# Loading four weight tiles together by parts of the contraction, and summing own squares on ScalarE and VectorE

## The chip, the cores and the metric

The kernel runs on the 8 NeuronCores of one Trainium2 chip. Each core computes its own tokens and nothing is exchanged between cores. The metric is the device time of one execution in microseconds, that of the slowest core. It was 421.28 us in the median of three runs (420.38 to 421.74).

## The reference, cut to what matters

One encoder layer in float32 over two sequences, 2,048 and 1,024 tokens wide 1,024. Half of the channels are mixed by a Fourier transform over sequence and channels, half by centred means of four window widths; then an output projection, a SwiGLU feed-forward part and norms.

```python
h = rmsnorm(x, norm1_g)
z = h @ w_in
za = z[..., :A_WIDTH].reshape(b, s, A_HEADS, A_HEAD_DIM)
zb = z[..., A_WIDTH:].reshape(b, s, B_GROUPS, B_GROUP_DIM)
ya = fourier_mix(za, w_fourier).reshape(b, s, A_WIDTH)
yb = pool_mix(zb, w_pool, pool_scale).reshape(b, s, B_WIDTH)
x = x + jnp.concatenate([ya, yb], axis=-1) @ w_out
h = rmsnorm(x, norm2_g)
x = x + (jax.nn.silu(h @ w_gate) * (h @ w_up)) @ w_down
```

## The kernel before

**Tiles.** A core owns 6 blocks of 64 tokens (384 in all). For the pooled half it takes 8 more tokens on each side of a block, so 480 columns: `xt` holds them transposed, 8 k-steps of 128 channels by 480. Every product is made of three matmuls (`three`, L877 to L881): each operand is split into a rounded high part and the rest, ScalarE rounds (Copy into float32r), VectorE subtracts to get the rest, and PE multiplies high by high, high by rest and rest by high into one PSUM bank. Weights come as tiles of 128 by 1,024 (512 KB) through four slots `w_raw`, `w_hi`, `w_lo`.

**The head.** The first work is z for the four pooled groups: tiles 0 to 3 of w_in times xt, widths 396, 408, 432 and 480 columns. Tiles 0 to 2 (`HALVED`) come in halves of 512 columns, that is four k-steps each. SP issues, in this order: first half of tile 0, xt part 0, first halves of tiles 1 and 2, xt parts 1 and 2, second half of 0, xt part 3, second halves of 1 and 2, xt part 4 (L371 to L381), then tile 3 whole, and from there the chunks of x with their tables. The xt parts hold 1, 1, 2, 2 and 2 k-steps. ScalarE (L560 to L578) and VectorE (L731 to L748) have the rounding and the rests written out by hand in the same order. PE (L893 to L915) runs 17 warm-up matmuls on a tile of ones, then for each k-step groups 0 to 2, then all eight k-steps of group 3.

**The own norm.** The pooled half needs 1/rms of the core's own columns (`own_rstd`). xt is squared in place: five k-steps by ScalarE (L558), three by GpSimd into `own_sq` (L424), which adds them up in `own_sum` with two pairs that VectorE has added (L754). PE sums over partitions with a tile of ones into bank 4 (L915, "the own sum"). VectorE reads that into `own_var` (L760), ScalarE takes the root after the second batch of tables, and VectorE makes own_rstd in four pieces, one behind each of the table batches 1 to 4 (L765).

**The Fourier products.** 24 chunks of x (128 tokens by 1,024 channels) are multiplied with a table of 130 columns, eight matmuls a chunk (L927), into the eight banks; the first chunk of a pass takes its banks in `FIRST_ORDER`. The table of a chunk is first scaled by the tokens' 1/rms: ScalarE squares the chunk (L528) and takes the root of two chunks at a time (L535), VectorE scales their tables (`variance`, `scale_tables`, L698 to L715). PE waits for `tab_scaled` of the batch; in chunk 0 it also waits until ScalarE has copied the pooled banks 0 to 3 to `zb` (L540), and for own_var ahead of bank 4. Fourteen slots hold x; the last three lie over xt_raw, so SP waits for the own sum ahead of the twelfth chunk (L391).

GpSimd then does the pooling proper, and later small products of the feed-forward part. Behind the Fourier products come the projections, the output product and the feed-forward part, all on PE.

Of the kernel before, what the change touches and what calls it, by code (L numbers as in the profile page):

```python
# [23 lines left out]
F32 = mybir.dt.float32  # L24
F32R = mybir.dt.float32r
# [3 lines left out]
P = 128  # L29
# [63 lines left out]
FIRST_ORDER = (7, 0, 1, 2, 5, 6, 4, 3)  # L93
# [11 lines left out]
HALVED = 3  # L105
FIRST, SECOND = slice(0, D // 2), slice(D // 2, D)
# [3 lines left out]
W_BEFORE_CHUNK = {0: (3,)}  # L110
# [9 lines left out]
WARM_UP = 17  # L120
OWN_ON_GPSIMD, OWN_ADDED_ON_VECTOR = 3, 2
# [49 lines left out]
def encoder(nc, xt, xown, x, table, shares, gains, eye, chan, wf, wp, w_in, w_out, w_gate, w_up, w_down, out):  # L171
    with ExitStack() as ctx:
# [18 lines left out]
        w_raw = [sb(f"w_raw{i}", [P, D]) for i in range(RAW)]  # L191
        w_hi = [sb(f"w_hi{i}", [P, D], F32R) for i in range(SPLIT)]
        w_lo = [sb(f"w_lo{i}", [P, D], F32R) for i in range(SPLIT)]
# [24 lines left out]
        own_sq, own_sum = (sb(f"own_{n}", [P, WIDE], at=window_at + 4 * WIDE * i) for i, n in enumerate(("sq", "sum")))  # L218
# [76 lines left out]
        def pool_gain(g):  # L295
# [17 lines left out]
        first_loaded = [sem(f"first_loaded{i}") for i in range(HALVED)]  # L313
        first_hi_done, first_ready = sem("first_hi_done"), sem("first_ready")
        eps_made = sem("eps_made")
        roots_warm, own_squared, own_pairs = sem("roots_warm"), sem("own_squared"), sem("own_pairs")
        ones_made, own_sq_chain, own_sum_made, own_norm = (
            sem("ones_made"), sem("own_sq_chain"), sem("own_sum_made"), sem("own_norm"))
# [32 lines left out]
        OWN_STEPS = 2 * OWN_ON_GPSIMD - 1 + OWN_ADDED_ON_VECTOR + 1  # L351

        with nc.Block() as block:
            @block.sync
            def _(sp):
# [9 lines left out]
                def load_first(i):  # L365
                    sp.dma_start(w_raw[i][:, FIRST], source(i)[:, FIRST]).then_inc(first_loaded[i], DMA)  # L366

                def load_second(i):
                    sp.dma_start(w_raw[i][:, SECOND], source(i)[:, SECOND]).then_inc(w_loaded[i], DMA)
# [12 lines left out]
                for j in range(CHUNKS):  # L382
# [7 lines left out]
                    if j == X_RAW - X_OVER_XT:  # L390
                        sp.wait_ge(own_sq_chain, OWN_STEPS)  # L391
# [25 lines left out]
            def _(pool):  # L417

                pool.wait_ge(xt_ready, KT - 2)
                for k in range(OWN_ON_GPSIMD):  # L420
                    into = own_sq if k else own_sum
                    if k:
                        pool.wait_ge(own_sq_chain, 2 * k - 1)
                    pool.tensor_tensor(into[:, :], xt_raw[:, k, :], xt_raw[:, k, :], ALU.mult).then_inc(own_sq_chain, 1)  # L424
                    if k:
                        pool.wait_ge(own_sq_chain, 2 * k)
                        pool.tensor_tensor(own_sum[:, :], own_sum[:, :], own_sq[:, :], ALU.add).then_inc(own_sq_chain, 1)
                for n, k in enumerate((KT - 1, OWN_ON_GPSIMD, OWN_ON_GPSIMD + 1)):
                    if k == KT - 1:
                        pool.wait_ge(own_squared, KT - OWN_ON_GPSIMD)  # L430
                    else:
                        pool.wait_ge(own_pairs, 1)
                    pool.wait_ge(own_sq_chain, 2 * OWN_ON_GPSIMD - 1 + n)
                    pool.tensor_tensor(own_sum[:, :], own_sum[:, :], xt_raw[:, k, :], ALU.add).then_inc(own_sq_chain, 1)
# [75 lines left out]
            def _(act):  # L510
# [56 lines left out]
                for k in range(1, 4):  # L567
                    round_xt(k)
# [539 lines left out]
```

## Time and profile before

| | before |
|---|---|
| time, median of 3 runs | 421.28 us (420.38 to 421.74) |
| time of the profiled execution | 420.73 us |
| its span, slowest core (5) | 418.9 us |
| spans of the eight cores | 417.9 to 418.9 us |
| mean granted clock of PE, by core | 0.991 (core 6), 0.995 to 0.999 (others) |
| PE busy | 407.6 us (97%) |
| VectorE busy | 224.3 us (54%) |
| ScalarE busy | 180.0 us (43%) |
| GpSimd busy | 93.3 us (22%) |
| moved by DMA | 62.97 MB, mean 150 GB/s |

Times count from the start of the span of the core that is read, core 5 unless another is named. "PE" are the matmuls, "PEld" the weight loads; a matmul's end is modelled, so start to start is the better measure. A float32 matmul without a split shows as two records. In brackets behind a row stands how long the engine was idle before it and what released it.

### The profile page before, as it was taken

The page shows a single profiled execution, that of the slowest core. Times are in us where ns is not written, and L with a number is a line of the kernel's source. Part 1 is how long each engine was busy: PE and PEld are TensorE (multiplying, and loading weights), DVE is VectorE, ACT ScalarE, POOL GpSimd, SP SyncE. Part 2 cuts the span into 40 slices and gives each one's busy share as a digit, 9 for nine tenths or more (in the row PEclk, how much of TensorE's full clock was granted, in tenths as well). Part 3 has the DMA queues.
Part 4 walks back from the last instruction along what each step waited for, and adds up shares of the span by engine and source line. Part 5 has one row for each costly group of instructions (what it writes and reads, how often), then busy time and mean ns, then how long its engine had stood idle before and what let it go on. Part 6 is the DMA issues. An engine that isn't in the chain of part 4 may idle for free.

```text
span 418.9 us, 6109 instructions; the slowest of 8 cores (417.9 to 418.9 us)
## 1 busy us (share of the span) xinstructions
PE 407.6 (97%) x2466; PEld 400.9 (96%) x2466; DVE 224.3 (54%) x343; ACT 180.0 (43%) x269; POOL 93.3 (22%) x98
## 2 busy tenths in 40 slices
PE   7899999999999999999999999999999999999993
PEld 6689999999999999999999999999999999999992
DVE  3788877887498566545354545444543332333203
ACT  4688674945343244443434343434333333232401
POOL 0360698000298010100100110011000011101201
PEclk9999999999999999999999999999999999999999
DMA  7999999363064234543434342434343444342003
GB/s 178 305 317 325 322 330 324 128 201 101 18 186 152 100 101 152 152 137 115 143 109 147 105 150 101 151 101 152 92 135 107 133 138 132 103 132 86 2 0 150
DMA packets 19755, 62.97 MB, mean 150 GB/s; under 512 B 2320, under 2 KB 4496, under 8 KB 19600
## 3 DMA queue, kind: packets, MB, share of 16 engines
q1 hardware_dynamic: 19584, 62.58, 47.6%
q8 instruction: 19, 0.31, 0.3%
q14 instruction: 8, 0.07, 0.0%
q10 hardware_dynamic: 144, 0.01, 0.0%
HBM read 61.01 MB, written 1.57 MB: 149 GB/s over the span
## 4 chain that ended last, share of the span: by engine, by line
PE 93%; DMA 3%; DVE 1%; SPq 1%; ACT 1%; issue 0%; POOL 0%; POOLq 0%; ACTq 0%
PE bank L879 27%; PE bank L880 27%; PE bank L881 27%; PE bank L927 10%; DMA w_raw<-in_w_in 3%; DVE w_lo L729 1%; SPq L363 0%; PE bank L959 0%; PE bank L1042 0%; DVE w_lo L680 0%; DVE n_lo L831 0%; SPq L366 0%; PE bank L1031 0%; ACT w_hi L518 0%; POOL y_out L507 0%
## 5 line engine op out<-in xcount | busy, mean ns | idle before, releaser
L680 DVE TENSOR_TENSOR w_lo<-w_raw,w_hi 128x1024 fp32r<-128x1024 f32 (+1 forms) x81 | 99.9, 1235 | 128.8 <-ACT w_hi L518 128.8
L518 ACT ACTIVATE w_hi<-w_raw 128x1024 fp32r<-128x1024 f32 (+1 forms) x81 | 83.9, 1037 | 84.4 <-PE bank L881 83.3
L879 PE MATMUL bank<-n_hi,w_hi 128*128 128x384 f32 x352 | 118.0, 335 | 0.3 <-DVE n_lo L831 0.3
L881 PE MATMUL bank<-n_hi,w_lo 128*128 128x384 f32 x352 | 117.6, 334 | 0.0
L880 PE MATMUL bank<-n_lo,w_hi 128*128 128x384 f32 x352 | 117.6, 334 | 0.0
L879 PEld LDWEIGHTS bank<-n_hi,w_hi 128*128 128x128 f32 x352 | 66.1, 188 | 0.7 <-DVE n_lo L831 0.6
L880 PEld LDWEIGHTS bank<-n_lo,w_hi 128*128 128x128 f32 x352 | 66.1, 188 | 0.1
L881 PEld LDWEIGHTS bank<-n_hi,w_lo 128*128 128x128 f32 x352 | 66.1, 188 | 0.0
L881 PE MATMUL bank<-h_hi,w_lo 128*128 128x384 f32 x176 | 58.8, 334 | 0.0
L879 PE MATMUL bank<-h_hi,w_hi 128*128 128x384 f32 x176 | 58.8, 334 | 0.0
L880 PE MATMUL bank<-h_lo,w_hi 128*128 128x384 f32 x176 | 58.8, 334 | 0.0
L499 POOL TENSOR_TENSOR silu_r<-silu,rstd 128x384 f32<-128x384 f32 x22 | 22.3, 1012 | 158.4 <-ACT silu L653 158.4
L927 PEld LDWEIGHTS bank<-tab,x_raw 128*128 128x128 f32 x384 | 43.1, 191 | 0.6 <-issue 0.4
L927 PE MATMUL bank<-tab,x_raw 128*128 128x130 f32 x384 | 43.3, 275 | 0.0
L879 PEld LDWEIGHTS bank<-h_hi,w_hi 128*128 128x128 f32 x176 | 33.0, 188 | 0.0
L880 PEld LDWEIGHTS bank<-h_lo,w_hi 128*128 128x128 f32 x176 | 33.0, 188 | 0.0
L881 PEld LDWEIGHTS bank<-h_hi,w_lo 128*128 128x128 f32 x176 | 33.0, 188 | 0.0
L653 ACT ACTIVATE silu<-gate_in 128x384 f32<-128x384 f32 x22 | 11.6, 525 | 40.4 <-DVE gate_in L845 40.4
L486 POOL TENSOR_TENSOR sq<-res 128x384 f32<-128x384 f32 x13 | 15.7, 1207 | 59.2 <-DVE res L862 55.9
L656 ACT ACTIVATE h_hi<-prod 128x384 fp32r<-128x384 f32 x22 | 11.6, 526 | 38.7 <-DVE prod L851 38.7
L528 ACT ACTIVATE junk<-x_raw 128x1024 bf16<-128x1024 f32 x24 | 25.3, 1054 | 6.8 <-DMA x_raw<-in_x 6.0
L879 PE MATMUL bank<-y_hi,w_hi 128*128 128x384 f32 x64 | 21.4, 334 | 0.0
(138 smaller groups left out, 469.7 us busy)
## 6 DMA issues: line engine op xcount, KB each, us to landing
x_raw<-in_x SPq DMA_DIRECT2D x24, 512.0 KB, 15.6
w_raw<-in_w_gate SPq DMA_DIRECT2D x22, 512.0 KB, 4.0
w_raw<-in_w_up SPq DMA_DIRECT2D x22, 512.0 KB, 4.0
w_raw<-in_w_down SPq DMA_DIRECT2D x16, 512.0 KB, 3.9
w_raw<-in_w_out SPq DMA_DIRECT2D x8, 512.0 KB, 4.9
w_raw<-in_w_down SPq DMA_DIRECT2D x8, 384.0 KB, 3.3
w_raw<-in_w_in SPq DMA_DIRECT2D x5, 512.0 KB, 14.3
w_raw<-in_w_in SPq DMA_DIRECT2D x6, 256.0 KB, 8.1
```

Of the source, the lines that this page charges most:

```text
L486: pool.tensor_tensor((sq if d else sq_sum)[:, :], res[:, d, :], res[:, d, :], ALU.mult).then_inc(sq_chain, 1)
L499: pool.tensor_tensor(silu_r[f % 2][:, :], silu[f % 2][:, :], rstd[:, :], ALU.mult).then_inc(silu_scaled, 1)
L518: act.activation(w_hi[i % SPLIT][:, 0:n], w_raw[i % RAW][:, 0:n], ACT.Copy).then_inc(w_hi_done, 1)
L528: act.activation(junk[:, :], x_raw[j % X_RAW][:, :], ACT.Square, accum_out=sums[:, j:j + 1]).then_inc(squares_done, 1)
L653: act.activation(silu[f % 2][:, :], gate_in[f % 2][:, :], ACT.Silu).then_inc(silu_done, 1)
L656: act.activation(h_hi[:, f, :], prod[f % 2][:, :], ACT.Copy).then_inc(h_hi_done, 1)
L680: dve.tensor_tensor(w_lo[i % SPLIT][:, 0:n], w_raw[i % RAW][:, 0:n], w_hi[i % SPLIT][:, 0:n].bitcast(F32), ALU.subtract).then_inc(w_ready, 1)
L729: dve.tensor_tensor(w_lo[i][:, SECOND], w_raw[i][:, SECOND], w_hi[i][:, SECOND].bitcast(F32), ALU.subtract).then_inc(w_ready, 1)
L879: pe.matmul(into, hi, m_hi, start=first, stop=False)
L880: pe.matmul(into, hi, m_lo, start=False, stop=False)
L881: return pe.matmul(into, lo, m_hi, start=False, stop=last)
L927: mm = pe.matmul(spectrum(f)[:, :, r, :], x_raw[j % X_RAW][:, f * P:(f + 1) * P], tab[:, j, :].rearrange("p (a t) -> p a t", a=2), start=f ...
```

## The change

All four w_in tiles of the pooled groups are loaded together, in five parts of 1, 1, 2, 2 and 2 k-steps as xt is: one DMA takes the same columns of four tiles, 512 B or 1 KB a row. SP issues weight part and xt part in turn. ScalarE rounds, and VectorE takes the rest of, a part of four tiles in one instruction; PE runs all four groups in each k-step, and in the last two, group by group. ScalarE squares all eight own k-steps, VectorE adds them in three instructions ahead of the first batch of tables; GpSimd has no part in it. PE does seven matmuls of chunk 0, the own sum, seven of chunk 1, and then bank 4 of both. ScalarE copies all four zb behind the root of chunks 0 and 1. 14 warm-up matmuls in place of 17.

```diff
-FIRST_ORDER = (7, 0, 1, 2, 5, 6, 4, 3)
+FIRST_ORDER = (7, 5, 6, 0, 1, 2, 3)
-HALVED = 3
+TOGETHER = 4
+OWN_STEPS = 3
-STAGE_ZB_AFTER_CHUNK = {0: (0, 1), 1: (2,), 3: (3,)}
+STAGE_ZB_AFTER_CHUNK = {1: (0, 1, 2, 3)}
-WARM_UP = 17
+WARM_UP = 14
...
-                load_first(0)
-                load_xt(0)
-                load_first(1)
-                load_first(2)
-                load_xt(1)
-                load_xt(2)
-                load_second(0)
-                load_xt(3)
-                load_second(1)
-                load_second(2)
-                load_xt(4)
+                def load_first(part):
+                    at = slice(P * XT_PARTS[part][0], P * XT_PARTS[part][1])
+                    tiles = w_in[HEADS:HEADS + TOGETHER, :, at].rearrange("g p c -> p g c")
+                    sp.dma_start(w_raws[:, 0:TOGETHER, at], tiles).then_inc(first_loaded[part], DMA)
+
+                for part in range(len(XT_PARTS)):
+                    load_first(part)
+                    load_xt(part)
...
                 round_xt(0)
                 round_first(1)
+                round_xt(1)
                 round_first(2)
-                for k in range(1, 4):
-                    round_xt(k)
-                round_second(0)
+                round_xt(2)
+                round_xt(3)
+                square_own(0)
+                square_own(1)
+                round_first(3)
                 round_xt(4)
                 round_xt(5)
-                round_second(1)
-                round_second(2)
+                square_own(2)
+                square_own(3)
+                round_first(4)
                 round_xt(6)
                 round_xt(7)
-                round_w(GROUPS - 1)
-                for k in range(OWN_ON_GPSIMD, KT):
+                for k in range(4, KT):
                     square_own(k)
...
+                dve.wait_ge(own_squared, KT)
+                add_own(xt_raw[:, 0:4, :], xt_raw[:, 0:4, :], xt_raw[:, 4:8, :], 0)
+                add_own(xt_raw[:, 0:2, :], xt_raw[:, 0:2, :], xt_raw[:, 2:4, :], 1)
+                add_own(own_sum[:, :], xt_raw[:, 0, :], xt_raw[:, 1, :], 2)
                 for b in range(BATCHES):
...
+                for k in range(XT_PARTS[-1][0]):
                     pe.wait_ge(xt_ready, k + 1)
+                    pe.wait_ge(first_ready, XT_PART_OF[k] + 1)
+                    for g in range(TOGETHER):
+                        first_product(g, k)
+                pe.wait_ge(w_ready, TOGETHER)
+                pe.wait_ge(xt_ready, KT)
+                for g in range(TOGETHER):
+                    first_product(g, KT - 2)
+                    first_product(g, KT - 1).then_inc(w_used, 1)
...
+                dft(0, FIRST_ORDER)
+                pe.wait_ge(own_added, OWN_STEPS)
+                pe.matmul(bank[4][:, 0:WIDE], ones[:, :], own_sum[:, :], start=True, stop=True).then_inc(own_sum_made, 1)
+                dft(1, FIRST_ORDER)
+                dft(0, (4,)).then_inc(chunk_used, 1)
+                dft(1, (4,)).then_inc(chunk_used, 1)
+                for j in range(2, CHUNKS - 1):
+                    dft(j, range(KT)).then_inc(chunk_used, 1)
+                dft(CHUNKS - 1, range(KT))
```

## Rows read from the trace of the kernel before

**Rows 1.** The chain of waits that ended last, page, by engine.

```profile
PE 93%; DMA 3%; DVE 1%; SPq 1%; ACT 1%; issue 0%; POOL 0%; POOLq 0%; ACTq 0%
```

**Rows 2.** The same chain in order of time, 30 to 76 us: start, length, what.

```profile
31.95 17.87 PE bank L927 x160
49.85 25.29 PE bank L927 x224
```

**Rows 3.** Timeline of VectorE: start, length, engine, line, operation, tiles, [idle before].

```profile
31.99 0.66 DVE L760 TENSOR_SCALAR own_var<-bank 128x480 f32<-128x480 f32 x1 [1.72 <-PE bank L915]
32.56 0.16 DVE L702 TENSOR_SCALAR chunk_var<-sums 128x2 f32<-128x2 f32 x1
...
33.61 0.43 DVE L715 TENSOR_TENSOR tab<-tab,chunk_rstd 128x260 f32<-128x260 f32 x1
...
48.47 1.33 DVE L715 TENSOR_TENSOR tab<-tab,chunk_rstd 128x260 f32<-128x260 f32 x1
```

**Rows 4.** Timeline of PE, pooled groups and own sum.

```profile
7.17 0.46 PE L879 MATMUL bank<-xt_hi,w_hi 128*128 128x396 f32 x1 [0.58 <-DVE xt_lo L685]
...
20.57 0.35 PE L879 MATMUL bank<-xt_hi,w_hi 128*128 128x396 f32 x1
...
22.29 0.35 PE L879 MATMUL bank<-xt_hi,w_hi 128*128 128x396 f32 x1
...
25.75 0.38 PE L879 MATMUL bank<-xt_hi,w_hi 128*128 128x480 f32 x1
...
30.98 0.96 PE L915 MATMUL bank<-own_sum,ones 128*128 128x480 f32 x2
```

**Rows 5.** Timeline of ScalarE, 12 to 26 us.

```profile
12.04 1.28 ACT L522 ACTIVATE xt_hi<-xt_raw,gain 128x480 fp32r<-128x480 f32 x2 [1.76 <-DMA xt_raw<-in_xt]
...
14.72 1.28 ACT L522 ACTIVATE xt_hi<-xt_raw,gain 128x480 fp32r<-128x480 f32 x2 [0.68 <-DMA xt_raw<-in_xt]
...
18.37 1.28 ACT L522 ACTIVATE xt_hi<-xt_raw,gain 128x480 fp32r<-128x480 f32 x2 [0.43 <-DMA xt_raw<-in_xt]
19.93 1.06 ACT L518 ACTIVATE w_hi<-w_raw 128x1024 fp32r<-128x1024 f32 x1 [0.28 <-DMA w_raw<-in_w_in]
20.90 2.57 ACT L558 ACTIVATE xt_raw<-xt_raw 128x480 f32<-128x480 f32 x5
23.37 1.04 ACT L528 ACTIVATE junk<-x_raw 128x1024 bf16<-128x1024 f32 x1
...
24.77 1.10 ACT L540 ACTIVATE zb<-bank 128x396 f32<-128x396 f32 x2 [0.27 <-PE bank L881]
```

**Rows 6.** Timeline of ScalarE on core 4, w tile 3.

```profile
20.62 1.06 ACT L518 ACTIVATE w_hi<-w_raw 128x1024 fp32r<-128x1024 f32 x1 [0.65 <-DMA w_raw<-in_w_in]
```

**Rows 7.** DMA queues, 2 to 10 us: packets, MB, share of 16 engines.

```profile
q1 hardware_dynamic: 843, 1.72, 92.5%
q10 hardware_dynamic: 140, 0.01, 1.4%
```

**Rows 8.** Timeline of VectorE, head.

```profile
7.46 0.69 DVE L725 TENSOR_TENSOR w_lo<-w_raw,w_hi 128x512 fp32r<-128x512 f32 x1 [0.35 <-ACT w_hi L550]
...
24.85 2.19 DVE L754 TENSOR_TENSOR xt_raw<-xt_raw 128x960 f32<-128x960 f32 x1
```

**Rows 9.** Timeline of PE on core 6.

```profile
10.19 0.46 PE L879 MATMUL bank<-xt_hi,w_hi 128*128 128x432 f32 x1 [1.59 <-DVE w_lo L725]
```

**Rows 10.** Stretches of core 6: busy (instructions) by engine, PEclk, DMA share, GB/s.

```profile
10.00:12.00 2.00, 1.81 (x7) 1.66 (x8) 1.28 (x3) 1.25 (x4) 0.00 (x0) 0.71 1.02 276
12.00:14.00 2.00, 2.00 (x7) 1.91 (x6) 1.44 (x3) 0.97 (x3) 0.00 (x0) 0.50 0.94 239
```

**Rows 11.** Spans and mean granted clock by core.

```profile
core 5: 418.9 us, clock 0.998
core 6: 417.9 us, clock 0.991
```

**Rows 12.** Page: rate of the DMA engines in 40 slices of the span.

```profile
GB/s 178 305 317 325 322 330 324 128 201 101 18 186 152 100 101 152 152 137 115 143 109 147 105 150 101 151 101 152 92 135 107 133 138 132 103 132 86 2 0 150
```

More of the change, by code:

```diff
@@ L117 @@
 MIX_BANK = 6
-WARM_UP = 17
-OWN_ON_GPSIMD, OWN_ADDED_ON_VECTOR = 3, 2
+WARM_UP = 14
 def pass_rows(x_prompt, x_sample):
@@ L188, in sb @@
             return nc.alloc_sbuf_tensor_at(name, shape, dt, offset=at)
-        w_raw = [sb(f"w_raw{i}", [P, D]) for i in range(RAW)]
-        w_hi = [sb(f"w_hi{i}", [P, D], F32R) for i in range(SPLIT)]
-        w_lo = [sb(f"w_lo{i}", [P, D], F32R) for i in range(SPLIT)]
+        w_raws = sb("w_raw", [P, RAW, D])
+        w_his = sb("w_hi", [P, SPLIT, D], F32R)
+        w_los = sb("w_lo", [P, SPLIT, D], F32R)
+        w_raw = [w_raws[:, i, :] for i in range(RAW)]
+        w_hi = [w_his[:, i, :] for i in range(SPLIT)]
+        w_lo = [w_los[:, i, :] for i in range(SPLIT)]
         res = sb("res", [P, KT, OWN])
@@ L217, in encoder @@
         window_at = mixing_at + 4 * GROUPS * WIDE
-        own_sq, own_sum = (sb(f"own_{n}", [P, WIDE], at=window_at + 4 * WIDE * i) for i, n in enumerate(("sq", "sum")))
+        own_sum = sb("own_sum", [P, WIDE], at=window_at)
         d_at = window_at + 8 * WIDE
@@ L417, in _ @@
             def _(pool):
[L419 to L434, printed above, removed]
                 chain = [0]
@@ L514, in round_w @@
                     n = tile_columns(i)
-                    act.wait_ge(w_loaded[i % RAW], DMA * (i // RAW + 1))
+                    act.wait_ge(w_loaded[i % RAW], DMA * (i // RAW + (i % RAW >= TOGETHER)))
                     if i >= SPLIT:
@@ L546, in round_spectrum, with round_first @@
                                    scale=g1(f)).then_inc(s_hi_done, 1)
-                def round_first(i):
-                    act.wait_ge(first_loaded[i], DMA)
-                    act.activation(w_hi[i][:, FIRST], w_raw[i][:, FIRST], ACT.Copy).then_inc(first_hi_done, 1)
-                def round_second(i):
-                    act.wait_ge(w_loaded[i], DMA)
-                    act.activation(w_hi[i][:, SECOND], w_raw[i][:, SECOND], ACT.Copy).then_inc(w_hi_done, 1)
+                def round_first(part):
+                    at = slice(P * XT_PARTS[part][0], P * XT_PARTS[part][1])
+                    act.wait_ge(first_loaded[part], DMA)
+                    rounded = act.activation(w_his[:, 0:TOGETHER, at], w_raws[:, 0:TOGETHER, at], ACT.Copy)
+                    if part < len(XT_PARTS) - 1:
+                        rounded.then_inc(first_hi_done, 1)
+                    else:
+                        rounded.then_inc(w_hi_done, TOGETHER)
                 def square_own(k):
@@ L895, in _, with first_product, dft @@
                     pe.matmul(bank[7][:, 0:P], ones[:, :], ones[:, :], start=True, stop=True)
[L897 to L918 removed]
+                def first_product(g, k):
+                    at = slice(k * P, (k + 1) * P)
+                    return three(bank[g][:, 0:GROUP_WIDE[g]], w_hi[g][:, at], w_lo[g][:, at], with_halo(xt_hi[:, k, :], g),
+                                 with_halo(xt_lo[:, k, :], g), k == 0, k == KT - 1)
+                for k in range(XT_PARTS[-1][0]):
+                    pe.wait_ge(xt_ready, k + 1)
+                    pe.wait_ge(first_ready, XT_PART_OF[k] + 1)
[6 more added lines that the diff above has]
+                    first_product(g, KT - 1).then_inc(w_used, 1)
+                def dft(j, fs):
                     r, first, last = j // PASS, j % PASS == 0, j % PASS == PASS - 1
                     pe.wait_ge(tab_scaled, j // BATCH + 1)
[L921 removed]
+                    for f in fs:
                         if j == 0:
@@ L930, in dft @@
                             mm.then_inc(bank_done, 1)
-                    if j < CHUNKS - 1:
-                        mm.then_inc(chunk_used, 1)
-                for j in range(CHUNKS):
-                    dft(j)
+                    return mm
+                dft(0, FIRST_ORDER)
[7 more added lines that the diff above has]
+                dft(CHUNKS - 1, range(KT))
                 def project_spectrum(h):
```

73 lines of the change are left out of this document (26 added, 47 removed).

## The prediction, made before the change was run

> **What bounds the kernel now.** I began with the page's chain that ended last: 93% of it is PE, 3% DMA, 1% each DVE and ACT [rows 1]. The kernel is a stream of products, and a change to its head is worth what it moves the start of the part that runs without gaps. So the next question is where that part begins. In the chain in order of time the discrete Fourier products (L927) form two runs: 160 records (80 matmuls, two records each) from 31.95 us in 17.87 us, and 224 from 49.85 us in 25.29 us [rows 2]. That gives 17.87/80 = 0.223 us a matmul and 1.79 us a chunk of eight, and a small break at chunk 10. VectorE's timeline says what the break is: own_var is read from bank 4 at 31.99 us, right behind the own sum on PE, a batch of tables takes from 32.56 to 33.61 + 0.43 = 34.04, so 1.48 us, and between these batches VectorE makes the four pieces of own_rstd; the sixth batch (chunks 10 and 11) ends at 48.47 + 1.33 = 49.80 us, just when PE starts chunk 10 [rows 3]. So from the end of the own sum, which I call X (31.79 us here), two chains of equal length run to chunk 10: PE's ten chunks, and VectorE's 17.9 us of tables and roots. Behind chunk 10 PE has no gap. X is the number to predict: the end moves with it.
>
> Now X itself. PE's timeline of the pooled groups: first product at 7.17 us; a k-step of three groups lasts from 20.57 to 22.29, 1.72 us; the fourth group's 24 matmuls run from 25.75 to 30.98, so 0.65 us a k-step; the own sum follows at once and is done 0.81 us later [rows 4]. All four groups therefore need 1.72 + 0.65 = 2.37 us a k-step, 19.0 us in all, out of 23.8 us between first product and own sum: 4.8 us of gaps, and that is what the change can win.
>
> **Landings.** ScalarE's timeline tells when loads arrive: it starts on xt part 2 at 12.04 us, part 3 at 14.72, part 4 at 18.37 and w tile 3 at 19.93 on core 5 [rows 5], and on w tile 3 at 20.62 on core 4 [rows 6]. In order of issue, xt part 2 completes the first 1,728 KB, xt part 3 2,464 KB and tile 3 3,968 KB. The change issues the same 3,968 KB in ten DMAs in place of twelve, and its last piece is xt part 4.
>
> **Small pieces.** A part of four tiles has 512 runs of 512 B or 1 KB in place of 128 of 2 KB or 4 KB. No run of before has a w piece that small, so I bound it. In the stretch from 2 to 10 us, queue 1 moved 843 packets of 2,040 B on average in 92.5% of 16 engines' 8 us, which is 140 ns each; queue 10 moved 140 packets of about 100 B in 1.4%, 13 ns each [rows 7]. A line through both gives 40 ns at 512 B and 73 ns at 1 KB. Parts 0 and 1 then take 512 x 40/16 = 1.28 us in place of 1.12 (+0.16 each), parts 2 to 4 take 2.34 in place of 2.24 (+0.10 each): +0.65 us at the end, +0.42 when part 2 is in. The ends: zero, if only bytes count, and 1,664 more packets at 140 ns over 16 engines, 14.6 us, if size doesn't matter at all. I take 0.65, since the small queue's row lies near the cheap end. The Trainium skill (DMA: Bandwidth & Descriptors, section Specifications) puts the smallest transfer that runs at line rate at 512 B; by that the extra is zero and the sum below is 0.65 us less. The 40 ns, an estimate against 35 for a quarter of a 2 KB packet, lean slightly against it.
>
> **PE's side.** Interpolated, 1,984 KB are in at 12.04 + 2.68 x 256/736 = 12.97 us, with the small pieces 13.4. Rounding xt(2) on ScalarE (0.64) and its rest on VectorE (0.69, as the 512-column rest in [rows 8]) and handing over put k-step 2 at 14.8 us. Six steps of 2.37 follow without a gap: the pooled groups end at 29.0 in place of 30.98. Part 1 (992 KB) comes in near 8.5 us by the same interpolation, so k-step 1 ends near 12.3, and PE then idles about 2.5 us before k-step 2, in one piece. The three warm-up matmuls less are worth nothing: PE waits for xt at 7.17 either way [rows 4].
>
> **The tables' side.** Here the change adds the wait that I think decides. VectorE now sums the own squares ahead of the first batch of tables, and waits for all eight; the first Fourier product waits for those tables. The last piece lands at 19.9 + 0.65 = 20.6 us (core 4: 21.3). Then: two roundings of xt, 2 x 0.64; four squares on ScalarE at 0.51 (five took 2.57 [rows 5]), 2.06; three additions of 1,920, 960 and 480 elements. A 512-element operation took 0.69 us [rows 8] and a two-element one 0.16 [rows 3], so 1.04 ns an element: 2.16 + 1.16 + 0.66 = 3.98. (The 960-element addition of today took 2.19 us [rows 8], beside GpSimd, which is idle at that point after the change; taken at that price the three cost 3.7 us more.) Then one batch of tables, 1.48, and 0.3 for handing over. Sum: 20.6 + 1.28 + 2.06 + 3.98 + 1.48 + 0.3 = 29.7 us, core 4 30.4. So the tables are later than PE, and of PE's gain of 2.0 us 1.3 stays on core 5 and 0.6 on core 4.
>
> **What comes behind.** PE then does seven matmuls of chunk 0 (1.56 us) ahead of the own sum (0.81): X = 29.7 + 1.56 + 0.81 = 32.1 on core 5, 32.8 on core 4. The 1.56 us done early aren't won: own_var, and all of VectorE's chain behind it, wait for the own sum, and chunk 10 still comes 17.85 us after X. PE would have its ten chunks ready 1.45 us sooner and waits there. ScalarE has the squares of chunks 0 and 1 (1.04 us each and a short read) and its root behind the own squares, done near 26.8, then the four copies zb (1.10 for two [rows 5]); the fourth waits for the end of the pooled groups, and the squares of chunks 2 and 3 are queued behind it, so their root comes near 32.6, just under own_var's end; with less cover there that is the next thing to be late. GpSimd's eight operations go; none was on the path, since the own sum on PE followed the last pooled product at once [rows 4]. SP issues two loads less, and its wait for the own sum ahead of the twelfth chunk gets shorter; I value both at nothing, as the sixth batch of tables, which needs that chunk, is bound by VectorE [rows 3].
>
> **The clock.** All cores wait for the slowest. Core 6 shows what an idle PE can cost: after 1.59 us without work its products resumed at 10.19 us [rows 9], and the granted clock was 0.71 from 10 to 12 us and 0.50 (1.2 of 2.4 GHz) from 12 to 14 [rows 10]: 0.58 + 1.0 = 1.6 us lost. It was hidden, as other cores waited for data then, and core 6 ended soonest of all at 417.9 us against 418.9 for core 5 [rows 11]. After the change the idle stretch is 2.5 us on each core, and from k-step 2 on nothing hides a loss: 29.0 + 1.6 = 30.6, X = 33.0 on such a core. Against 31.79 that is +1.2, with a core that loads later +1.5.
>
> **Forecast**: some core falls to the low clock behind the gap, the tables are barely ahead of it, X moves by +1.3 us. On the profiled execution's own time 420.73 + 1.3 = 422.0; that execution lies 0.55 under the median of the three runs, so 421.28 + 1.3 = 422.6. Chance 0.40, own range 421.9 to 423.4.
>
> **Rivals.** (a) No core that matters loses its clock: the tables alone set X, +0.3 to +1.0, 421.6 to 422.3. For it: core 5 kept a mean of 0.998 through its own waits [rows 11]. Chance 0.25. (b) Small pieces are dear. A quarter of the way from the line to the 2 KB packet's price (65 and 90 ns) makes parts 0 to 4 take 4.16 + 8.64 = 12.8 us where 2,048 KB take 8.96 now, 3.8 us more in place of 0.65, and all of it lands on the tables: +3 to +5, 424 to 426. Against it stands the small queue's row. Chance 0.15; between it and the forecast (moderately dear, with a low clock), +2 to +3, another 0.10. (c) The other side: the loads get faster. From 2 to 10 us the queue moved 1.72 MB, 215 GB/s, while the page shows over 300 in most slices from 10.5 us on [rows 12]; twelve issues of mostly 240 and 256 KB become four of these and six of twice that size. If every part lands 1.8 us sooner (a tenth of the 18 us), the pooled groups end at 27.2 and the tables at 27.9, X = 30.3, -1.5, 419.8. It decides from 1.6 us on; smaller pieces speak against it. Chance 0.10.
>
> **Numbers.** A difference under 0.3%, 1.26 us here, can't be told from none. Slower by more: 0.22 of the forecast's 0.40, 0.02 of (a), all 0.25 of (b) and its neighbour: 0.49. Faster by more: 0.09 of (c). Same: the remaining 0.42. The range from 420.4 to 425.2 leaves out most of (c) and the upper half of (b).
>
> **What would show it.** In the changed profile: k-step 2 starts near 14.8 us behind one idle stretch; the first tab on VectorE ends 1.5 us behind the third addition, near 30 us, and the first L927 follows it; own sum ends at 32 to 33; PE waits for the sixth batch at chunk 10; some core shows a granted clock of 0.5 near 15 to 18 us. Wrong if the first Fourier product follows the pooled groups with the tables long done, or xt part 4 lands under 19 us or over 23.

## The result and the profile after

The changed kernel took 440.26 us in the median of six runs (439.99 to 440.67), the kernel before 421.66 (420.38 to 422.77, six runs): a ratio of 1.0443, interval 1.0407 to 1.0479. The time lies outside the predicted range. One thing has to be known to read this: all six runs of the changed kernel have cores at a mean granted clock near 0.93, the profiled run of the kernel before has none (0.991 to 0.999), and the spans show what that costs. The profiled execution took 439.99 us; spans and mean clock of its cores:

```profile
core 0: 438.2 us, clock 0.928
core 1: 438.1 us, clock 0.927
core 2: 418.8 us, clock 0.997
core 3: 417.8 us, clock 0.998
core 4: 437.0 us, clock 0.926
core 5: 437.1 us, clock 0.928
core 6: 438.1 us, clock 0.930
core 7: 437.9 us, clock 0.930
```

Cores 2 and 3 end where the cores of the kernel before end (417.9 to 418.9 us). The other six end 19 us later, in pairs (0 and 1, 4 and 5, 6 and 7). Stretches of core 0; behind the busy times and instruction counts of PE, PEld, DVE, ACT and POOL stand the granted clock, the DMA share and GB/s:

```profile
49.00:53.00 4.00, 3.98 (x35) 3.98 (x36) 3.48 (x10) 2.58 (x6) 3.83 (x7) 1.00 0.99 341
54.00:58.00 4.00, 4.00 (x33) 4.00 (x32) 1.84 (x8) 3.21 (x8) 3.75 (x8) 0.81 1.00 310
...
100.00:150.00 50.00, 50.00 (x259) 49.87 (x259) 33.09 (x46) 19.07 (x30) 20.37 (x15) 0.81 0.33 103
150.00:214.00 64.00, 64.00 (x325) 63.66 (x324) 31.46 (x40) 22.38 (x29) 7.09 (x7) 0.81 0.36 108
214.00:264.00 50.00, 50.00 (x290) 50.00 (x289) 23.24 (x31) 19.02 (x24) 6.09 (x6) 1.00 0.40 126
```

The same stretches of core 2:

```profile
100.00:150.00 50.00, 49.72 (x286) 49.13 (x285) 35.10 (x44) 19.72 (x28) 21.71 (x16) 1.00 0.33 104
150.00:214.00 64.00, 64.00 (x371) 64.00 (x370) 33.57 (x44) 26.18 (x34) 8.12 (x8) 1.00 0.46 140
```

A busy share of 100% hides all of it: PE is busy to the full on both cores, and core 0 gets 259 matmuls done where core 2 does 286. From 54 to 214 us core 0 runs at 0.81, neither of the two levels 1.2 and 2.4 GHz. With 290 against 334 matmuls from 54 to 100 us it did 874 where core 2 did 991, so it lost 12% of 160 us, 19 us: the whole of the difference. The Trainium skill (TensorE: Matmul & The Clock Gate, Part 1) knows this level, 13/16 of the clock, as a current limit that takes a whole die once three of its cores run dense matmuls and holds while the load lasts. The level agrees; the rest doesn't agree with the rows: here one pair of a die fell and the other ran on, it ended after 160 us with the matmuls as dense as before, and the kernel before, with PE busy for 97% of its span, kept 0.99 on all eight cores.

Apart from the clock the head did what it was rebuilt to do. PE's timeline on core 0:

```profile
6.67 0.45 PE L864 MATMUL bank<-xt_hi,w_hi 128*128 128x396 f32 x1 [0.45 <-DVE xt_lo L663]
...
10.36 0.45 PE L864 MATMUL bank<-xt_hi,w_hi 128*128 128x396 f32 x1 [1.03 <-DVE xt_lo L663]
...
13.87 0.46 PE L864 MATMUL bank<-xt_hi,w_hi 128*128 128x396 f32 x1 [0.88 <-DVE xt_lo L663]
...
16.37 0.34 PE L864 MATMUL bank<-xt_hi,w_hi 128*128 128x396 f32 x1
...
18.78 0.34 PE L864 MATMUL bank<-xt_hi,w_hi 128*128 128x396 f32 x1
...
28.50 1.83 PE L907 MATMUL bank<-tab,x_raw 128*128 128x130 f32 x14
30.17 0.97 PE L915 MATMUL bank<-own_sum,ones 128*128 128x480 f32 x2
30.97 16.87 PE L907 MATMUL bank<-tab,x_raw 128*128 128x130 f32 x146
49.02 7.25 PE L907 MATMUL bank<-tab,x_raw 128*128 128x130 f32 x59 [1.18 <-DVE tab L693]
```

Three stops of about a microsecond or less, then from k-step 2 on no gap: 2.41 us a k-step. The Fourier products begin at 28.50 us, 3.4 us sooner than on core 5 before [rows 2], but the own sum ends at 30.97, only 0.8 us sooner [rows 4], and PE now stands still for 1.18 us ahead of chunk 10, where it had waited 0.2 us. (Core 5 was the latest of the cores before: over the eight, X had its median at 31.2.) VectorE on core 0:

```profile
23.00 3.35 DVE L716 TENSOR_TENSOR xt_raw<-xt_raw 128x1920 f32<-128x1920 f32 x2 [0.67 <-ACT xt_raw L533]
26.39 0.66 DVE L716 TENSOR_TENSOR own_sum<-xt_raw 128x480 f32<-128x480 f32 x1
...
28.02 0.43 DVE L693 TENSOR_TENSOR tab<-tab,chunk_rstd 128x260 f32<-128x260 f32 x1
31.18 0.66 DVE L745 TENSOR_SCALAR own_var<-bank 128x480 f32<-128x480 f32 x1 [2.73 <-PE bank L915]
...
32.80 0.43 DVE L693 TENSOR_TENSOR tab<-tab,chunk_rstd 128x260 f32<-128x260 f32 x1
...
44.88 0.74 DVE L670 SCALAR_TENSOR_TENSOR chunk_rstd<-chunk_tmp 128x2 f32<-128x2 f32 x1
45.65 0.84 DVE L672 TENSOR_TENSOR chunk_rstd<-chunk_rstd,chunk_var 128x2 f32<-128x2 f32 x1
46.52 1.02 DVE L674 SCALAR_TENSOR_TENSOR chunk_rstd<-chunk_rstd,chunk_tmp 128x2 f32<-128x2 f32 x1
47.65 1.32 DVE L693 TENSOR_TENSOR tab<-tab,chunk_rstd 128x260 f32<-128x260 f32 x1
```

The sums take 4.05 us, the first tables end at 28.45. VectorE then has nothing for 2.73 us, as own_var waits for PE, and the chain behind it ends with the sixth batch at 48.97, again 0.8 us sooner [rows 3]. The page's chain by engine has taken it up:

```profile
PE 91%; DVE 3%; DMA 2%; ACT 1%; issue 1%; SPq 1%; POOL 0%; POOLq 0%; DVEq 0%; ACTq 0%
```

DVE has 3% of it where it had 1% [rows 1]: from own_var to chunk 10 the path now runs through VectorE. ScalarE on core 0:

```profile
12.37 1.28 ACT L496 ACTIVATE xt_hi<-xt_raw,gain 128x480 fp32r<-128x480 f32 x2 [1.12 <-DMA xt_raw<-in_xt]
...
16.52 1.29 ACT L496 ACTIVATE xt_hi<-xt_raw,gain 128x480 fp32r<-128x480 f32 x2 [0.78 <-DMA xt_raw<-in_xt]
...
19.65 1.27 ACT L496 ACTIVATE xt_hi<-xt_raw,gain 128x480 fp32r<-128x480 f32 x2
20.82 2.15 ACT L533 ACTIVATE xt_raw<-xt_raw 128x480 f32<-128x480 f32 x4
...
28.56 0.57 ACT L514 ACTIVATE zb<-bank 128x480 f32<-128x480 f32 x1 [0.78 <-PE bank L866]
...
31.44 0.30 ACT L509 ACTIVATE chunk_std<-sums,eps 128x2 f32<-128x2 f32 x1
```

Parts 2 and 3 still arrive late (a DMA released them), part 4 doesn't: ScalarE takes it at 19.65 without waiting. The root of the second batch (31.44) stands behind the four zb copies and two squares.

### The profile page after: what moved, and what is told of

Read it like the earlier page. It is cut to its first block, busy times and chain, and to the rows that moved or that the text cites. A ratio compares the mean times of both kernels' runs of the same rounds, so it can differ in the third digit from the quotient of the medians.

```text
span 438.2 us, 6093 instructions; the slowest of 8 cores (417.8 to 438.2 us)
## 1 busy us (share of the span) xinstructions
PE 426.8 (97%) x2460; PEld 420.9 (96%) x2460; DVE 220.2 (50%) x343; ACT 181.3 (41%) x270; POOL 82.3 (19%) x90
## 4 chain that ended last, share of the span: by engine, by line
PE 91%; DVE 3%; DMA 2%; ACT 1%; issue 1%; SPq 1%; POOL 0%; POOLq 0%; DVEq 0%; ACTq 0%
PE bank L864 28%; PE bank L866 27%; PE bank L865 27%; PE bank L907 7%; DMA xt_raw<-in_xt 2%; DVE tab L693 1%; DVE own_tmp L668 1%; ACT junk L502 1%; PE bank L945 0%; PE bank L1028 0%; DVE chunk_rstd L674 0%; DVE chunk_rstd L672 0%; SPq L368 0%; DVE chunk_rstd L670 0%; SPq L363 0%
## 5 line engine op out<-in xcount | busy, mean ns | idle before, releaser
L658 DVE TENSOR_TENSOR w_lo<-w_raw,w_hi 128x1024 fp32r<-128x1024 f32 (+1 forms) x80 | 97.5, 1221 | 137.5 <-ACT w_hi L492 137.5
L864 PE MATMUL bank<-n_hi,w_hi 128*128 128x384 f32 x352 | 122.0, 347 | 0.0
L866 PE MATMUL bank<-n_hi,w_lo 128*128 128x384 f32 x352 | 121.5, 345 | 0.0
L865 PE MATMUL bank<-n_lo,w_hi 128*128 128x384 f32 x352 | 121.5, 345 | 0.0
L864 PEld LDWEIGHTS bank<-n_hi,w_hi 128*128 128x128 f32 x352 | 69.7, 198 | 0.3 <-issue 0.2
L865 PEld LDWEIGHTS bank<-n_lo,w_hi 128*128 128x128 f32 x352 | 69.7, 198 | 0.2 <-issue 0.2
L866 PEld LDWEIGHTS bank<-n_hi,w_lo 128*128 128x128 f32 x352 | 69.7, 198 | 0.0
L907 PEld LDWEIGHTS bank<-tab,x_raw 128*128 128x128 f32 x384 | 47.2, 206 | 2.5 <-DVE tab L693 2.1
L907 PE MATMUL bank<-tab,x_raw 128*128 128x130 f32 x384 | 47.8, 291 | 1.3 <-DVE tab L693 1.2
L864 PE MATMUL bank<-y_hi,w_hi 128*128 128x384 f32 x64 | 23.5, 368 | 0.0
```

The source lines that it names most:

```text
L658: dve.tensor_tensor(w_lo[i % SPLIT][:, 0:n], w_raw[i % RAW][:, 0:n], w_hi[i % SPLIT][:, 0:n].bitcast(F32), ALU.subtract).then_inc(w_ready, 1)
L864: pe.matmul(into, hi, m_hi, start=first, stop=False)
L865: pe.matmul(into, hi, m_lo, start=False, stop=False)
L866: return pe.matmul(into, lo, m_hi, start=False, stop=last)
L907: mm = pe.matmul(spectrum(f)[:, :, r, :], x_raw[j % X_RAW][:, f * P:(f + 1) * P], tab[:, j, :].rearrange("p (a t) -> p a t", a=2), start=f ...
```

## The experiments

The kernels ran on five more occasions, each on one chip with the kernel before beside them. "Fell" counts executions in which a core's mean granted clock was below 0.96; "at full clock" is the median of the others. The first comparison stands on top; its eight executions of the changed kernel are the six timed ones and two more. Its chip has no number on record: it is counted here as one of its own, but may be the third or the fourth.

| chip | kernel | fell | at full clock, us |
|---|---|---|---|
| first | before | 0 of 6 | 421.66 |
| first | changed | 8 of 8 | none |
| second | before | 2 of 23 | 421.0 |
| second | changed (d) | 1 of 12 | 420.58 |
| second | a, own sum first | 1 of 12 | 420.60 |
| second | b, before with the new order on PE | 0 of 6 | 422.29 |
| second | c, head filled | 0 of 5 | 423.82 |
| third | before | 1 of 17 | 420.9 |
| third | changed (e) | 8 of 8 | none |
| third | b2, as b | 5 of 6 | 421.98 |
| third | g, wait filled by eleven | 4 of 13 | 421.40 |
| third | f, own sum first, zb spread | 3 of 6 | 419.40 |
| fourth | before | 1 of 19 | 421.4 |
| fourth | changed (k) | 8 of 8 | none |
| fourth | h, before with a stop | 2 of 12 | 421.98 |
| fourth | i, own_rstd later | 5 of 8 | 419.65 |
| fourth | j, f and i together | 5 of 6 | 419.34 |
| fifth | before | 1 of 35 | 421.2 |
| fifth | changed (o), m, n, l | 0 of 48 | 420.41, 421.04, 420.29, 421.86 |
| second | before | 1 of 23 | 421.0 |
| second | changed (p) | 0 of 12 | 420.54 |
| second | q, as l | 2 of 12 | 421.90 |

**The changed kernel again**, unedited: d, e, k, o and p.

> The changed kernel itself, on the chip of the other three. Both theories: 439 to 441 us, with one to four pairs of cores at a mean clock of 0.93 in every execution, and the kernel before beside it at 420 to 423 with all cores over 0.99. If the changed kernel too runs at 418 to 421 here, the low clock belongs to the chip of the first comparison and not to the kernel.

> The changed kernel once more, nothing edited. On the chip of the first comparison it ran at 440 us in every execution, with pairs of cores at a granted clock near 0.81 for 160 us; on the chip of the second it ran at 420.64, ratio 0.9993. Theory 'own work' (what the change does by itself, at full clock, is nothing that can be measured): 420.3 to 421.3 us, spans of 418 us, ratio 0.997 to 1.001, wherever the clock stays at 1.0. Theory 'chip' (the low clock belongs to a chip, not to the kernel): if this chip is another than the first, over nine executions in ten stay at full clock, as with the kernel before. Rival 'kernel' (the changed kernel draws the low clock and the second chip was the exception): 435 to 441 us in most executions, and the kernel before not. If the chip is the first one again: 440 us again by both, and the other kernels of this call then tell where it comes from.

> The changed kernel again, nothing edited, to tell which kind of chip this is: 440 in most executions with pairs of cores at 0.93 in the mean, as on the first and third chip, or 420.6 as on the second. The other three kernels of this call are read by it.

> The changed kernel, nothing edited: says what kind of chip this is, and is one corner of a square of four (TensorE's stops in the head left or filled, its stop at chunk 10 left or filled). On a chip like the first, the third and the fourth: 440 us, two to four pairs of cores at 0.93 in the mean in nearly every execution; where a trace shows when a pair fell, 4.4 to 5.3 us after both of its cores resumed from a stop of about 1 us, be it ahead of k-step 2 or at chunk 10. If it runs at 420.6, the square says nothing on the clock, and only the times at full clock count.

> The changed kernel, nothing edited, to read the other kernel of this call by: 440 in nearly every execution (as on three chips) or 420.4 to 420.7 (as on two).

On the first, third and fourth chip it fell in every execution, on the two others in 1 of 36, and the kernel before in 2 of 42 on the three and 4 of 81 on the two. Nor is the one in 36 the fall of the first comparison: it took 473.64 us with all eight cores at 0.81 to 0.90 in the mean, where the 24 took 439 to 441 us with pairs at 0.93. (Deeper falls like this one, 453 to 477 us, make up everything counted as "fell" on the second and fifth chips except q's 442.09, and two of g's four.) So neither 'chip' nor 'kernel' holds alone: it takes both. Only the second chip was seen twice, so for the others a chip can't be told from its occasion. Where the clock stays up the ratios are 0.9993 (0.9979 to 1.0006), 0.9983 (0.9968 to 0.9997) and 0.9984 (0.9969 to 0.9999): the change by itself wins 0.3 to 0.7 us, little more than the noise.

**The order of own sum and chunk 0** (a on the changed kernel, b on the kernel before):

```diff
-                dft(0, FIRST_ORDER)
                 pe.wait_ge(own_added, OWN_STEPS)
                 pe.matmul(bank[4][:, 0:WIDE], ones[:, :], own_sum[:, :], ...
...
+                dft(0, FIRST_ORDER + (4,)).then_inc(chunk_used, 1)
```

```diff
+                early = (7, 0, 1, 2, 5, 6, 3)
+                dft(0, early)
                 pe.wait_ge(own_sq_chain, OWN_STEPS)
                 pe.matmul(bank[4][:, 0:WIDE], ones[:, :], own_sum[:, :], ...
+                dft(1, early)
+                dft(0, (4,)).then_inc(chunk_used, 1)
+                dft(1, (4,)).then_inc(chunk_used, 1)
```

> The changed kernel with the own sum on PE moved back ahead of chunk 0; nothing else differs. In the changed kernel six cores ran for 160 us at a granted clock of 0.81, four of them from about 53.7 us on, some 5 us after PE had stood still for 1.1 to 1.3 us at chunk 10. Theory 'stop': that standstill, reached by all cores almost together, is what brings the low clock. Here own_var comes about 1.5 us sooner, so the standstill at chunk 10 shrinks to 0.2 to 0.8 us and there should be no 0.81, or only in one pair of cores now and then: 417 to 420 us, cores at 416.5 to 418. Theory 'head': the new head (two gaps, then dense four-group steps) brings it, as on cores 4 and 5, which fell at 19 us. Then pairs of cores still run at 0.81 for 160 us in nearly every execution: 437 to 440 us.

> The kernel before, with PE's order of the changed one alone: seven matmuls of chunk 0 ahead of the own sum. Loads, rounding and own squares stay as before. The end of the own sum moves back by about 1.6 us (7 matmuls at 0.223), and with it VectorE's chain to the sixth batch of tables, so PE stands still at chunk 10 for 1.3 to 1.5 us. Theory 'stop': pairs of cores run at 0.81 as in the changed kernel, 437 to 441 us, with falls near 54 to 56 us. Theory 'head': the head is that of before, so no 0.81: 421.3 + 1.6 = 422.9 us, within 422 to 424.

The order alone, in the kernel before, costs 1.3 us between the medians at full clock, 1.6 by the ratio (1.0039, 1.0024 to 1.0054): the own sum ends at 32.5 on core 0, where it ended at 31.0, and the chain behind it moves along. Taken out of the changed kernel it gives almost nothing (420.65, 0.9987, 0.9975 to 1.0000), although the own sum is done at 28.90. Why, a's VectorE says:

```profile
29.10 0.66 DVE L745 TENSOR_SCALAR own_var<-bank 128x480 f32<-128x480 f32 x1 [1.37 <-PE bank L914]
31.17 0.17 DVE L680 TENSOR_SCALAR chunk_var<-sums 128x2 f32<-128x2 f32 x1 [1.42 <-ACT junk L502]
...
32.43 0.43 DVE L693 TENSOR_TENSOR tab<-tab,chunk_rstd 128x260 f32<-128x260 f32 x1
```

The second batch now waits 1.42 us for ScalarE's squares, which stand behind the four zb copies. So f spreads these:

```diff
-STAGE_ZB_AFTER_CHUNK = {1: (0, 1, 2, 3)}
+STAGE_ZB_AFTER_CHUNK = {1: (0, 1), 2: (2,), 3: (3,)}
...
+                dft(0, (7, 5, 6, 0, 1, 2, 4, 3)).then_inc(chunk_used, 1)
```

> The changed kernel with the own sum on TensorE ahead of all of chunk 0 (as in the run before, which gave 420.65), and with ScalarE's four copies of the pooled groups spread out again: two behind the root of chunk 0, one behind each of the next two, so that the squares of chunks 2 and 3 do not stand behind all four. Theory 'tables' (from the own sum to chunk 10 VectorE's chain of tables sets the start of the stream, and it is now held up by ScalarE's queue, which delivers the root of the second batch late): the second batch of tables comes about 1 us sooner than the 32.4 us of the own-sum-first kernel, the wait at chunk 2 vanishes, chunk 10 starts 0.5 to 1 us sooner than there (48.6), spans of 417.0 to 417.7, 419.6 to 420.3 us, ratio 0.996 to 0.999. Rival 'arrival' (chunks 10 and 11 come in too late for a sooner sixth batch): chunk 10 starts as before, 420.6, ratio 0.998 to 1.001, with VectorE idle ahead of a batch. Rival 'queue': the copy of the last pooled group now comes later and TensorE waits for it in chunk 0: +0.5 us or more.

```profile
28.09 0.97 PE L914 MATMUL bank<-own_sum,ones 128*128 128x480 f32 x2
28.89 23.28 PE L907 MATMUL bank<-tab,x_raw 128*128 128x130 f32 x203
```

That is PE's timeline of f on core 0: from the own sum on no wait, neither at chunk 2 nor at chunk 10 (two other cores waited 0.82 us there). At full clock it beats the kernel before, 0.9959 (0.9944 to 0.9973), somewhat more than 'tables' had said. But three of its six executions were at 439 us, so on that chip the kernel before is the better one in the median.

**The wait at chunk 10.** Filled in the changed kernel, by eleven products (g), then by five (n):

```diff
+                    if j == 10:
+                        for _ in range(5):
+                            pe.matmul(bank[7][:, 400:512], ones[:, :], ones[:, 0:112], start=False, stop=False)
```

> The changed kernel with eleven products of ones into 112 columns of a bank's unused part ahead of chunk 10, about as long as the 1.1 us that TensorE waits there for the sixth batch of tables. They compute nothing that is used. Theory 'own work': TensorE's wait at chunk 10 is wholly behind the tables, so filling it costs nothing: spans within 0.4 us of the changed kernel's in the same call, 420.3 to 421.3, and the wait ahead of chunk 10 shrinks from 1.1 us to under 0.5. Rival: the wait is not set by the tables but by the arrival of data, and the products come on top: +0.7 us or more. Theory 'stop': on a chip where the changed kernel falls to 0.81 near 54 us, this one does not fall there; theory 'head': it falls as the changed kernel does.

> The changed kernel with five products of ones in place of eleven ahead of chunk 10: eleven took 2.6 us for a wait of 1.1 and cost 1.2 us; five take 1.2. At full clock 420.3 to 421.0 then, as the changed kernel, and TensorE's wait at chunk 10 below 0.3 us. The stops in the head stay. Theory 'restart': falls near 19 us stay, none near 54: fewer executions and fewer pairs than the changed kernel, more than the kernel before. Theory 'stop': as the kernel before, under one execution in six. Theory 'head': as the changed kernel, 440.

Eleven took 2.60 us and chunk 10 began 1.2 us later, so g's 421.4 at full clock says nothing against 'own work'; five took 1.26 us and cost nothing (420.30 beside 420.41 for o). The wait is wholly behind the tables. It is GpSimd that makes them late: in the changed kernel, as before, its products zb times own_rstd start at the last own_rstd piece, and the two-element operations of the sixth batch then take 0.74 to 1.02 us in place of 0.16 (VectorE's rows above). i moves that piece by one batch:

```diff
-OWN_VAR_AFTER, OWN_STD_AFTER, OWN_NORM_AFTER = 0, 1, (1, 2, 3, 4)
+OWN_VAR_AFTER, OWN_STD_AFTER, OWN_NORM_AFTER = 0, 1, (1, 2, 3, 5)
```

> The changed kernel with the fourth piece of own_rstd made behind the sixth batch of tables in place of the fifth. GpSimd's first products (zb times own_rstd, 4 us) wait for that piece, and in the changed kernel they run beside the sixth batch, whose two-element operations take 0.8 to 1.0 us there in place of 0.16. Theory 'tables': the sixth batch comes over 3 us sooner, TensorE's 1.1 us wait at chunk 10 is gone, chunk 10 starts near 48.0 us (its nine chunks in a row behind the 0.28 us wait at chunk 2), spans of 416.7 to 417.3, 419.2 to 420.0 us, ratio 0.995 to 0.998. Rival 'arrival': chunks 10 and 11 land too late, and a part of the wait stays. Rival 'later': the seventh batch, now beside GpSimd's products, comes late for chunk 12 and TensorE waits there instead. Theory 'stop': on a chip where the changed kernel runs at 440, this one stays near 419.6 in most executions; theory 'head': 439 there, as the head is that of the changed kernel.

> The kernel with own sum first and the copies of the pooled groups spread (419.4 at full clock, ratio 0.9959), and the fourth piece of own_rstd behind the sixth batch as well. There two of eight cores of the profiled execution still waited 0.82 us at chunk 10, six did not, and three of six executions fell to the low clock. Theory 'tables': those waits go too, 418.5 to 419.4 us, spans of 416.0 to 416.8, ratio 0.993 to 0.996; theory 'stop': on a chip where the changed kernel runs at 440, at most one execution in four falls. Rival: TensorE waits on chunk 12 in their place, 419.4 or more, and falls as often.

The sixth batch of i, on VectorE, core 0:

```profile
43.68 0.16 DVE L670 SCALAR_TENSOR_TENSOR chunk_rstd<-chunk_tmp 128x2 f32<-128x2 f32 x1
43.88 0.16 DVE L672 TENSOR_TENSOR chunk_rstd<-chunk_rstd,chunk_var 128x2 f32<-128x2 f32 x1
44.07 0.16 DVE L674 SCALAR_TENSOR_TENSOR chunk_rstd<-chunk_rstd,chunk_tmp 128x2 f32<-128x2 f32 x1
44.34 0.43 DVE L693 TENSOR_TENSOR tab<-tab,chunk_rstd 128x260 f32<-128x260 f32 x1
```

It ends at 44.77 in place of 48.97 and the wait at chunk 10 is gone; the rival 'later' holds in part, as five cores now wait 0.27 to 0.96 us at chunk 12. At full clock 419.65, 0.9953 (0.9933 to 0.9973). j waits 0.45 to 1.46 us at chunk 12 on six cores, and its one execution at full clock, 419.34, is no faster than f. Both fell in most executions, against what 'stop' said.

**What draws the low clock.** b2 is b on the third chip. h puts a stop into the kernel before and leaves its head alone:

```diff
+        stall = sb("stall", [P, 192])
...
+                    if b == 4:
+                        dve.reciprocal(stall[:, 0:P], ones[:, :])
+                        dve.reciprocal(stall[:, P:P + 24], ones[:, 0:24])
```

> The kernel before, with only TensorE's order of the changed kernel: seven products of chunk 0, then the own sum, chunk 1, then the two with the block that is staged last. Theory 'stop' (the pairs of cores fall to 0.81 when TensorE of all cores stands still at chunk 10 for a microsecond and restarts together): on a chip where the changed kernel falls, this one falls too, near 54 us, 437 us or more; on a chip where it does not, 422.3 as before. Theory 'head' (the idle stretches among the pooled groups do it): never below 0.98 in the records, 422.3 on any chip. Both: at full clock +1.0 to +1.9 us against the kernel before (422.29 and 1.0039 in the run before this one), as the own sum ends 1.56 us later and the chain of tables behind it moves with it.

> The kernel before with two reciprocals of ones on VectorE ahead of its fifth batch of tables, 152 columns in all; nothing reads them. By the 0.90 us that one of 120 columns takes they delay the sixth batch by about 1.1 us, so that TensorE, which in the kernel before comes to chunk 10 just as the sixth batch is ready, stands still there for about 1.1 us on all cores, as in the changed kernel, with the head, the loads and the squares left as they were. Theory 'stop': on a chip where the changed kernel runs at 440, this one does too (near 441: 19.5 us for the low clock and 1.1 for the delay), with pairs of cores at 0.81 from about 55 us on, in most executions; on a chip where the changed kernel keeps its clock, 422.0 to 422.6. Theory 'head' (the denser or otherwise spaced head of the changed kernel draws the low clock): 422.0 to 422.6 on any chip.

With the head of the kernel before and only PE's order changed, which makes a wait of 1.17 to 1.18 us at chunk 10, b2 fell in 5 of 6 where the kernel before fell in 1 of 17. Filling the wait (g) took the changed kernel on that chip from 8 of 8 to 4 of 13. On the third chip, then, adding the wait at chunk 10 raised the falls and filling it lowered them. It isn't all: f, in whose trace two cores alone wait there, still fell in 3 of 6 on that chip (8 pairs of 24, where the changed kernel had 22 of 32). On the fourth chip h stood still for 1.0 us on every core of its trace and fell in only 2 of 12, and with no wait at chunk 10 in their traces i fell in 5 of 8 and j in 5 of 6, though in 6 pairs of 32 and 7 of 24 where the changed kernel had 21 of 32. And of the pairs in the traces not all fell behind chunk 10. Core 2 of k:

```profile
14.00:18.00 4.00, 3.92 (x20) 3.75 (x21) 2.83 (x5) 4.00 (x8) 0.00 (x0) 1.00 1.00 356
20.00:24.00 4.00, 4.00 (x20) 3.84 (x19) 3.33 (x4) 3.91 (x8) 0.00 (x0) 0.81 0.99 311
```

Its PE had stood for 1.33 us ahead of k-step 2, to 14.07 us. In the traces at hand (the first profile, e, b2 and k) nine pairs fell. By the clock record the cores of seven of them fell 4.4 to 5.2 us after they had resumed at chunk 10, and those of two 4.9 to 5.3 us after they had resumed at k-step 2. Seven pairs of the same traces resumed at chunk 10 and didn't fall, nor did the four of h, nor any in the traces of the two other chips. So each traced fall follows a restart, but a restart isn't enough.

One thing parts the two kinds in these traces. Each core counted from its own start, the two cores of the seven pairs that fell had resumed at chunk 10 within 0.04 to 0.20 us of each other; those of the seven that didn't fall were 0.27 to 1.23 us apart, and the four pairs of h 0.59 to 2.24. This was read off afterwards and no run tests it; at k-step 2 it doesn't part them (four pairs of the first profile and e resumed there 0.07 to 0.20 us apart and did not fall for it), and on the second and fifth chips pairs that close kept their clock.

**The square** (stops of the head filled, of chunk 10 filled, of both) was to part restart from dense work:

```diff
-WARM_UP = 14
+WARM_UP = 18
...
+                    if k < 2:
+                        for _ in range((4, 6)[k]):
+                            pe.matmul(bank[7][:, 0:P], ones[:, :], ones[:, :], start=True, stop=True)
```

> The changed kernel with ten extra matmuls of ones by ones behind each of the first two k-steps, so that PE has no gap, or one under 1 us, in the head; the standstill at chunk 10 stays. Theory 'head': no 0.81, or far less often: 419 to 421 us. Theory 'stop': no fall near 19 us any more, but falls near 54 us as before in several pairs: 437 to 440 us. Cores that keep their clock end at 417.5 to 419 in either case.

> The changed kernel with TensorE's stops in the head filled: four warm-up products more, four products of ones behind k-step 0 and six behind k-step 1 (0.9 and 1.3 us by the 2.15 us that ten took). The stop at chunk 10 stays. At full clock 420.6 to 422.0. Theory 'restart' (a pair falls behind a stop of both its cores of about a microsecond, wherever that is): no fall near 19 us, falls near 54 us left, so fewer pairs than the changed kernel on the same chip, but most executions still 438 to 440. Theory 'stop' (chunk 10 alone): as the changed kernel. Theory 'head': as the kernel before.

> Both fillings together: no stop of TensorE over 0.5 us from 7 us to 70 us. At full clock 420.6 to 422.0. Theory 'restart': falls as rare as in the kernel before, under one execution in six. Rival 'work' (the changed kernel draws the low clock by the dense products of all cores at the same time, with or without a stop ahead of them): still half of the executions or more at 438 to 441.

> The kernel with both of TensorE's stops filled again, beside the changed kernel, as the chip of the run before never fell. At full clock 421.85 there. If the changed kernel of this call runs at 440: theory 'restart' has this one at 421 to 422.7 in at least five executions of six; rival 'work' has it at 438 to 442 in half of them or more. If the changed kernel stays at 420.4 here, this says nothing on the clock.

(c has ten such products behind each of k-steps 0 and 1, and the warm-up of the changed kernel.) It came on chips where the changed kernel doesn't fall, so of the clock it says nothing; the two executions of q that fell (442.09 and 473.19 us) stand beside three of 46 of the kernel before there. At full clock c's ratio to the kernel before is 1.0071 (1.0058 to 1.0084), its own sum ending 2.2 us later than in the changed kernel; m, with 2.1 us of fillings in place of 4.3, costs 0.6 us against o (0.9997 against 0.9983), and l 1.4.

Not settled: whether dense work without any stop would fall on the three chips, why b2 fell so much oftener on the third than h on the fourth (that h's pairs resumed further apart would fit, and is not tested), and what a chip or an occasion has that makes it fall. The fillings are no clean test either: they multiply ones. The Trainium skill (TensorE: Matmul & The Clock Gate, Part 1) says that all-ones operands don't trip that limit; no run here shows it. If it holds here too, a filling lightens the load like a stop and leaves a step where it ends.

## Why the prediction was wrong

**The step that failed is "the clock".** It forecast that some core falls to 0.50 behind one idle stretch of 2.5 us ahead of k-step 2, for +1.3 us. On core 0 the idle time came in stops of 0.45, 1.03 and 0.88 us, and no core went to 0.50 there, in this trace or in those of d, e, k, o and p. Core 2 came nearest to the forecast, one stop of 2.15 us, and kept its clock (0.997 in the mean):

```profile
14.93 0.45 PE L864 MATMUL bank<-xt_hi,w_hi 128*128 128x396 f32 x1 [2.15 <-DVE xt_lo L663]
```

What came in its place was another fall. Pairs of cores went to 0.81 for 160 us, some behind the stop at k-step 2, most behind the wait at chunk 10, and each lost 19 us; what sets that fall off stays open. The text had worked out that wait, 1.45 us, and counted it as PE's lost time alone; that a stop of PE could cost more than its own length was in it only for the head. No rival came near 440: the dearest was 426.

**The rest, read at full clock**, where the forecast of +1.3 us is wrong as well (-0.3 to -0.7):

- *X sets the end*: held for this change, not in general. X came to 30.97 on core 0 in place of 32.1 to 33.0. Its median over the cores was 31.2 before and is 30.5 to 30.8 in d, o and p, and the time moved by -0.3 to -0.7; b moved it to 33.0 and the time by +1.3 to +1.6. But a moved it to 29.2 and won nothing over the changed kernel, as its tables then waited for ScalarE.
- *Small pieces, +0.65 us*: too dear. Part 2 was in at 12.37, and under 12.7 on seven of the eight cores, where bytes alone gave 12.97 and the small pieces 13.4, and ScalarE took the last piece at 19.65, without a wait, in place of 20.6 to 21.3. The Trainium skill's rule that was set against it (DMA: Bandwidth & Descriptors, Specifications: 512 B runs at line rate) agrees with these rows.
- *PE's side, end at 29.0*: k-step 2 began at 13.87 in place of 14.8, and the pooled groups ended at 28.5, six steps of 2.44 us (forecast 2.37).
- *The tables' side, 29.7*: right in kind, 1.25 us too late. Rounding 1.27, squares 2.15, additions 4.05 and tables 1.49 (26.96 to 28.45) stand against 1.28, 2.06, 3.98 and 1.48; the miss is the landing (0.95) and the hand-over (0.3). The tables were then not later than PE: 28.45 against 28.50.
- *Seven matmuls ahead of the own sum aren't won*: right; without them (a) X is 28.90, though that alone wins nothing either.
- *Chunk 10 at X + 17.85 with a wait of 1.45*: 18.05 to 18.13 on the six cores then still at full clock, and 1.1 to 1.18. The 17.85 was counted from 31.95 [rows 2] in place of X; from X it was 18.06 on core 5 before. The root of the second batch, named as "the next thing to be late", cost no more than 0.1 of it: on core 6 VectorE waited 0.18 us for it, and PE 0.28 us at chunk 2.

## What to carry to other kernels

A short stop of the engine that sets the time, reached by all cores at the same point, can be followed by a loss far longer than itself (here 19 us behind stops of about 1 us, without proof that the stop alone was the cause): look at each core's granted clock behind it, for a level between the two known ones. Judge such a change on several chips and say how many executions fell, as one comparison can give +4.4% and the next -0.1% for the same program. And where a small operation is stretched from 0.16 to 1 us beside another engine's start, try moving that start (i, one index changed, 0.9953 at full clock).

## What the runs showed of the hardware

A granted clock of 0.81, taken and given back by pairs of cores (0 and 1, 2 and 3, 4 and 5, 6 and 7), for 159.9 to 160.8 us in each of nine traced falls, with some 19 us more for this kernel. The same program drew it in all 24 executions of three comparisons and in none of 36 on two other chips, where one execution fell deeper instead.
